# Seven Strassen products for each a/b tile pair of a feed-forward up projection, their weight pieces made by GpSimd

## The chip, the cores and the metric

The kernel runs on one core of one Trainium2 chip. The metric is the device time of one execution in microseconds. Five engines work side by side: TensorE (matmuls, PE in the profile, with its weight loads as PEld), VectorE (DVE), ScalarE (ACT), GpSimd (POOL) and SyncE (SP), which issues most DMAs. They meet only at semaphores.

## The reference

One layer of a streaming encoder on 1024 prompt frames and 32 new frames, 1056 columns in all, everything in float32. The change lies in its gated feed-forward part (`w_up` is 1024 by 5632, `w_down` 2816 by 1024):

```python
def conv_ffn(h, buf, w_up, w_dw, b_dw, w_down):
    """Gated MLP; causal depthwise conv (width 3) on the activated branch before GELU."""
    L = h.shape[1]
    up = h @ w_up
    a, b = jnp.split(up, 2, axis=-1)
    full = jnp.concatenate([buf, a], axis=1)
    conv = b_dw + sum(full[:, t:t + L] * w_dw[t] for t in range(CONV_W))
    y = (jax.nn.gelu(conv) * b) @ w_down
    return y, full[:, -(CONV_W - 1):]
...
    ffn_out, new_conv = conv_ffn(rmsnorm(x, g_ffn), conv_buf, w_up, w_dw, b_dw, w_down)
    x = x + ffn_out
```

## The kernel before

Activations lie transposed, 128 channels on the partitions and the 1056 frames along a row; a weight tile is 128 partitions by 1024 numbers, eight blocks of 128x128. To keep float32 accuracy on TensorE's fast float32 path each operand is split into a high part (rounded) and a low part (what is left), and every product is three matmuls: high x high, high x low, low x high. `three` (L520, the matmul itself is L524) issues them for one block in three chunks of 352 columns, the weights loaded anew for each matmul; `product` (L541) does so for the blocks of a tile and accumulates in three PSUM banks, one of two sets in turn.

SyncE loads the weight tiles in stream order into two buffers (`load_tile`, L426). GpSimd's `split` (L488) makes the high part (L493, the addition of a broadcast zero that rounds) and the low part (L495) of a tile, as soon as TensorE is done with the tile two before. So weights are one tile ahead.

The stages run one after the other: input projections with attention among them, gates and branches, the output projection (eight tiles, `S_OUT`), the feed-forward part, then the p embedding (`S_PLE`), its gate (`S_PGATE`) and the last norm.

In the feed-forward part the 22 tiles f of `a` and the 22 of `b` each contract eight blocks (`up`, L759), 72 matmuls. VectorE takes an `a` tile out of PSUM with the norm's factor (`ffn_a`, L1348), ScalarE starts the convolution (L972), VectorE adds its other two taps (L1359, L1362), ScalarE does the GELU; VectorE takes out `b` (L1365), multiplies (`ffn_mid`, L1376), ScalarE rounds the product (L982) and VectorE makes its low part (`ffn_lo`, L1381). Two f make a group, whose down product (`down`, L763) contracts two blocks for each of eight output tiles, 144 matmuls; VectorE adds each output tile to the residual `x_res` (`down_add`, L1391, by L1332). The order on TensorE is written out: four up tiles of a group, then the down product of the group before.

Of the kernel before, what the change touches and what calls it, by code (L numbers as in the profile page):

```python
# [20 lines left out]
ALU = mybir.AluOpType  # L21
# [43 lines left out]
S_PLE = S_FFN + 6 * GROUPS  # L65
S_PGATE = S_PLE + 2
TILES = S_PGATE + KT
# [50 lines left out]
def tile_at(s):  # L118

    if s >= S_FFN + 4 and s < S_PLE - 2:  # L120
        i = (s - S_FFN - 4) % 6
        return s - i + (0, 1, 4, 5, 2, 3)[i]
    if s >= S_FFN + 4 and s < S_PLE - 2:
        i = (s - S_FFN - 4) % 6
        return s - i + (0, 1, 4, 5, 2, 3)[i]
    if s >= S_OUT:
        return s
# [24 lines left out]
def ffn_up(f):  # L152

    return S_FFN + (f if f < 4 else 6 * (f // 4) - 2 + f % 4)


def ffn_down(g):

    return S_FFN + 4 + 6 * g + 4 if g < GROUPS - 1 else S_PLE - 2

# [45 lines left out]
def build(nc, xT, pT, w_stream, w_group, relr, g_cols, bias_cols, pool_cols, dw_cols, ckT, cv, cpoolT, cconvT,  # L206
          o_y, o_pool_p, o_pool_s, o_k, o_v, o_conv):
    ctx = ExitStack()
    with ctx:
# [22 lines left out]
        w_hi = [fixed(f"w_hi{k}", [KT * P], F32R) for k in range(2)]  # L232
        w_lo = [fixed(f"w_lo{k}", [KT * P], F32R) for k in range(2)]
        rms = fixed("rms", [T])
# [26 lines left out]
        mid_hi = at("mid_hi", [4, T], F32R, R0)  # L261
        mid_lo = at("mid_lo", [4, T], F32R, R0 + 4 * TB)
        FW = 4352
        a_row = at("a_row", [AW], F32, R0 + 8 * TB)
        conv = at("conv", [CWID], F32, R0 + 8 * TB + FW)
        gel = at("gel", [T], F32, R0 + 8 * TB + 2 * FW)
        b_row = at("b_row", [T], F32, R0 + 8 * TB + 2 * FW + TB)
        mid = at("mid", [T], F32, R0 + 8 * TB + 2 * FW + 2 * TB)
        p_raw = at("p_raw", [2, T], F32, R0 + 14 * TB)
        assert 8 * TB + 2 * FW + 3 * TB <= 14 * TB  # L270
        ple = at("ple", [KT, T], F32, R0)
        gate_sb = at("gate_sb", [T], F32, R0 + 8 * TB)
        p_hi = at("p_hi", [2, T], F32R, RU)
        p_lo = at("p_lo", [2, T], F32R, RU + 2 * TB)
        assert 4 * TB <= PAIRS * UW * 4
# [71 lines left out]
        ps_o = bank(7, P)  # L347
        ps_norm = [bank(6, CW), bank(7, CW), bank(6, CW)]
# [54 lines left out]
        x_again = [sem(f"x_again{k}") for k in range(KT)]  # L403
        conv0_done = sem("conv0_done")
# [20 lines left out]
        def _(sp):  # L425
# [54 lines left out]
            for s in range(3 * PAIRS + 8, TILES):  # L480
                load_tile(s, s % 2)
# [5 lines left out]
        def _(pool):  # L487
# [25 lines left out]
            with pool.Fori(S_JOB // 2 + 1, TILES // 2) as i:  # L513
                for k in range(2):
                    split(2 * i + k, i, k, tile_done, 2 * i + k - 1 - S_JOB)


        @block.tensor
        def _(pe):
# [229 lines left out]
            tile_ready(S_OUT)  # L749
            product((J_OUT, J_OUT - 1), 0, m_hi, m_lo, ready=(m_split, 1)).then_inc(tile_done, 1)  # L750
            tile_ready(S_OUT + 1)
            product((J_OUT + 1, J_OUT), 1, m_hi, m_lo).then_inc(tile_done, 1)
            with pe.Fori(1, KT // 2) as i:
                for k in range(2):
                    tile_ready(2 * i + k + S_OUT)
                    product((J_OUT + k, 2 * i + k + J_OUT - 1), k, m_hi, m_lo).then_inc(tile_done, 1)


            def up(job, s, k, **kw):  # L759
                tile_ready(s)  # L760
                product(job, k, h2_hi, h2_lo, **kw).then_inc(tile_done, 1)

            def down(g, job):  # L763

                pe.wait_ge(mid_split, 2 * g + 2)
                for m in range(KT):
                    k = m // 4
                    if m % 4 == 0:
                        tile_ready(ffn_down(g) + k)
                    product((job + m, job + m - 1), k, mid_hi, mid_lo, x0=2 * (g % 2), w0=2 * (m % 4), n=2  # L770
                            ).then_inc(tile_done if m % 4 == 3 else part_done, 1)

            up((J_FFN + 1, J_FFN), S_FFN, 0, ready=(h_split, KT + 1))
            norm(J_FFN, J_FFN - 1, 2 * (KT - 1))
            for n in range(1, 4):
                up((J_FFN + 1 + n, J_FFN + n), ffn_up(n), n % 2)
            for g in range(1, GROUPS):
                j = J_GROUP + 12 * (g - 1)
                for n in range(4):
                    up((j + n, j + n - 1), ffn_up(4 * g + n), n % 2)  # L780
                down(g - 1, j + 4)
            down(GROUPS - 1, J_DOWN)


# [6 lines left out]
            for m in range(KT):  # L791
                tile_ready(S_PGATE + m)
                product((J_PGATE + m, J_PGATE + m - 1), m % 2, h2_hi, h2_lo,
                        ready=(h_split, 2 * KT + 1) if m == 0 else None).then_inc(tile_done, 1)
# [6 lines left out]
        def _(act):  # L801
# [158 lines left out]
            for k in range(KT):  # L960
                act.wait_ge(evacuated, J_OUT + k + 1)
                act.activation(h2_hi[:, k, :], x_res[:, k, :], ACT.Copy, scale=g_col(1, k)).then_inc(hi_done, 1)
                square(x_res[:, k, :], KT + k)

            act.wait_ge(tile_done, S_FFN - S_JOB)
            act.dma_start(p_raw[:], pT).then_inc(p_loaded, 16)
            root(4, J_FFN, J_FFN)

            def ffn_tile(f, job):

                act.wait_ge(evacuated, job + 1)
# [3 lines left out]
                act.activation(conv_new[:, f, 2:4], a_row[:, AW - 2:AW], ACT.Copy).then_inc(conv_kept, 1)  # L975
                act.wait_ge(conv_done, f + 1)
                act.activation(gel[:, 0:SEQ], conv[:, 0:SEQ], ACT.Gelu_apprx_tanh)
                act.activation(gel[:, SEQ:T], conv[:, SEQ + 2:CWID], ACT.Gelu_apprx_tanh).then_inc(gelu_done, 1)
                act.wait_ge(mid_ready, f + 1)
                if f >= 4:  # L980
                    act.wait_ge(tile_done, ffn_down(f // 2 - 2) + 2 - S_JOB)
                act.activation(mid_hi[:, f % 4, :], mid[:], ACT.Copy).then_inc(mid_hi_done, 1)  # L982

            ffn_tile(0, J_FFN + 1)
            ffn_tile(1, J_FFN + 3)
            act.wait_ge(p_loaded, 16)
# [11 lines left out]
            root(5, J_NORM3, J_NORM3)  # L998
# [5 lines left out]
            root(6, J_NORM4, J_NORM4)  # L1004
# [538 lines left out]
```

## Time and profile before

| what | value |
|---|---|
| median of 3 runs | 1628.82 us (1628.69 to 1630.73) |
| the profiled execution's own time | 1629.12 us |
| its span in the trace | 1627.1 us |
| PE busy | 1576.9 us (97%) |
| PEld busy | 1533.3 us (94%) |
| DVE busy | 752.5 us (46%) |
| POOL busy | 558.2 us (34%) |
| ACT busy | 327.8 us (20%) |
| granted TensorE clock, mean | 0.99 |

Busy time is the time in which an engine has an instruction under way. Matmuls are pipelined, so that the distance between their starts, not the length of one, is the price of a matmul. An instruction of VectorE or GpSimd that waits for a resource after it has started counts as busy: its length against that of an undisturbed twin shows the wait. L12 is line 12 of the kernel. "x3" at the end of an instruction's row is how many were merged in it, "128x352 f32" a shape; in square brackets stands how long the engine had been idle and what released it.

### The profile page before, as it was taken

The numbers are of one execution on the slowest core, as the hardware profiler recorded it, in microseconds if no ns is written. First come the engines' busy times: TensorE is split into PE (matmuls) and PEld (weight loads), VectorE is DVE, ScalarE is ACT, GpSimd is POOL, SyncE is SP. The second block draws the span as 40 slices with busy tenths as digits, with TensorE's granted clock in tenths as the row PEclk, the third lists the DMA queues.
The fourth block names the chain that finished last, engine by engine and source line by source line (L and its number), as shares of the span: only waits on it lengthen the run. The fifth ranks groups of instructions, "written<-read, shape, count | busy, mean of one in ns | idle before, by whom it ended". The sixth has DMA issues, their size and how long they took to land.

```text
span 1627.1 us, 23324 instructions
## 1 busy us (share of the span) xinstructions
PE 1576.9 (97%) x10088; PEld 1533.3 (94%) x10088; DVE 752.5 (46%) x956; ACT 327.8 (20%) x541; POOL 558.2 (34%) x282
## 2 busy tenths in 40 slices
PE   7999999999999999999999999999999999999992
PEld 7988888889999999989999999999999999999992
DVE  7665444433231154455434444343344534467555
ACT  5025444443000021122110101001010100113211
POOL 2331311223343433334343433433333434343330
PEclk9999999999999999999999999999999999999996
DMA  6410211101111132121111111111111111111102
GB/s 236 132 37 15 83 69 40 34 27 46 46 40 52 39 111 87 52 66 39 52 39 53 39 52 39 52 40 53 39 52 39 45 47 52 40 44 49 39 14 107
DMA packets 27879, 91.11 MB, mean 56 GB/s; under 512 B 4472, under 2 KB 4480, under 8 KB 27656
## 3 DMA queue, kind: packets, MB, share of 16 engines
q1 hardware_dynamic: 24904, 79.86, 15.7%
q10 hardware_dynamic: 2880, 9.84, 1.6%
q8 instruction: 77, 1.26, 0.3%
q14 instruction: 18, 0.15, 0.0%
HBM read 83.00 MB, written 9.83 MB: 57 GB/s over the span
## 4 chain that ended last, share of the span: by engine, by line
PE 93%; DVE 3%; issue 2%; DMA 1%; ACT 1%; SPq 0%; DVEq 0%
PE ps L524 73%; PE ps L536 4%; PE ps L538 4%; PE ps L537 4%; PE ps L659 2%; PE ps L681 2%; PE ps L633 2%; DMA x_in<-xT 1%; DVE acc L1082 1%; DVE x_res L1448 1%; DVE h_lo L1022 1%; DVE rms L1114 0%; DVE rms L1037 0%; PE ps L601 0%; DVE acc L1031 0%
## 5 line engine op out<-in xcount | busy, mean ns | idle before, releaser
L493 POOL TENSOR_TENSOR w_hi<-w_raw,zero 128x1024 fp32r<-128x1024 f32 x122 | 230.8, 1892 | 1006.6 <-PE ps L524 734.0
L524 PE MATMUL ps<-h_hi,w_hi 128*128 128x352 f32 x1536 | 332.8, 325 | 6.5 <-DVE gap L1036 2.9
L524 PE MATMUL ps<-h_hi,w_lo 128*128 128x352 f32 x1536 | 331.0, 323 | 0.0
L524 PE MATMUL ps<-h_lo,w_hi 128*128 128x352 f32 x1536 | 330.7, 323 | 0.0
L495 POOL TENSOR_TENSOR w_lo<-w_raw,w_hi 128x1024 fp32r<-128x1024 f32 x122 | 325.5, 2668 | 9.6
L524 PEld LDWEIGHTS ps<-h_hi,w_hi 128*128 128x128 f32 x1536 | 261.2, 189 | 9.4 <-issue 9.4
L524 PEld LDWEIGHTS ps<-h_hi,w_lo 128*128 128x128 f32 x1536 | 263.8, 188 | 0.0
L524 PEld LDWEIGHTS ps<-h_lo,w_hi 128*128 128x128 f32 x1536 | 260.8, 188 | 0.0
L1332 DVE TENSOR_TENSOR x_res<-ps,x_res 128x1056 f32<-128x1056 f32 x96 | 120.6, 1256 | 148.2 <-PE ps L524 148.2
L536 PE MATMUL ps<-h_hi,w_hi 128*128 128x352 f32 x480 | 160.3, 334 | 10.1 <-DVE w_lo L1064 8.7
L538 PE MATMUL ps<-h_hi,w_lo 128*128 128x352 f32 x480 | 155.1, 323 | 0.0
L537 PE MATMUL ps<-h_lo,w_hi 128*128 128x352 f32 x480 | 154.8, 323 | 0.0
L524 PE MATMUL ps<-mid_hi,w_hi 128*128 128x352 f32 x528 | 114.2, 324 | 0.0
L524 PE MATMUL ps<-mid_hi,w_lo 128*128 128x352 f32 x528 | 113.8, 323 | 0.0
L524 PE MATMUL ps<-mid_lo,w_hi 128*128 128x352 f32 x528 | 113.7, 323 | 0.0
L536 PEld LDWEIGHTS ps<-h_hi,w_hi 128*128 128x128 f32 x480 | 90.8, 189 | 11.8 <-issue 8.7
L972 ACT ACTIVATE conv<-a_row,dw 128x1058 f32<-128x1058 f32 x22 | 28.0, 1274 | 357.8 <-DVE a_row L1052 357.8
L537 PEld LDWEIGHTS ps<-h_lo,w_hi 128*128 128x128 f32 x480 | 91.3, 190 | 0.2
L538 PEld LDWEIGHTS ps<-h_hi,w_lo 128*128 128x128 f32 x480 | 90.7, 189 | 0.0
L524 PEld LDWEIGHTS ps<-mid_hi,w_lo 128*128 128x128 f32 x528 | 90.7, 188 | 0.0
L524 PEld LDWEIGHTS ps<-mid_hi,w_hi 128*128 128x128 f32 x528 | 90.0, 189 | 0.0
L524 PEld LDWEIGHTS ps<-mid_lo,w_hi 128*128 128x128 f32 x528 | 89.7, 188 | 0.0
(169 smaller groups left out, 1726.0 us busy)
## 6 DMA issues: line engine op xcount, KB each, us to landing
w_raw<-w_stream SPq DMA_DIRECT2D x124, 512.0 KB, 3.6
x_in<-xT SPq DMA_DIRECT2D x8, 528.0 KB, 9.1
x_res<-xT ACTq DMA_DIRECT2D x8, 528.0 KB, 6.6
o_y<-x_res ACTq DMA_DIRECT2D x8, 528.0 KB, 2.9
bias_lines<-bias_line SPq DMA_DIRECT2D x1, 3072.0 KB
bias_sb<-bias_lines SPq DMA_DIRECT2D x4, 640.0 KB, 5.1
o_v<-vT SPq DMA_DIRECT2D x4, 272.0 KB, 2.1
o_k<-kT SPq DMA_DIRECT2D x4, 272.0 KB, 2.5
```

The source lines that it names most:

```text
L493: pool.tensor_tensor(w_hi[k][:], w_raw[k][:], zero[:].broadcast_to([P, KT * P]), ALU.add).then_inc(w_hi_done, 1)
L495: pool.tensor_tensor(w_lo[k][:], w_raw[k][:], w_hi[k][:].bitcast(F32), ALU.subtract).then_inc(w_split, 1)
L524: mm = pe.matmul(out[:, c, :], w, x[:, c * CW:(c + 1) * CW], start=first and n == 0, stop=last and n == 2)
L536: pe.matmul(out, w_hi[k][:, col], x_h, start=b == 0, stop=False)
L537: pe.matmul(out, w_hi[k][:, col], x_l, start=False, stop=False)
L538: mm = pe.matmul(out, w_lo[k][:, col], x_h, start=False, stop=b == KT - 1)
L633: mm = pe.matmul(ps_s[h][:, 0:first], qT[j % 2][rows, t * P:(t + 1) * P], kT[j % 2][rows, k0:k0 + first], start=True, stop=True)
L659: mm = pe.transpose(ps_turn(n)[:, i * P:(i + 1) * P], p_sb[h][:, b * P:(b + 1) * P], ident[:])
L681: mm = pe.matmul(ps_o[cols, :], v_tok[j % 2][:, t + 1 - nb + b, cols], pt, start=b == 0, stop=b == nb - 1)
L972: act.activation(conv[:], a_row[:, 0:CWID], ACT.Identity, bias=dw[:, f + 3 * FT:f + 3 * FT + 1], scale=dw[:, f:f + 1]).then_inc(conv0_done, 1)
L1022: dve.scalar_tensor_tensor(out=dst_lo[:, k, :], in0=x[:, k, :], scalar=g_col(which, k), in1=dst_hi[:, k, :].bitcast(F32), op0=ALU.mult, op ...
L1332: dve.tensor_tensor(by_chunk(x_res[:, m, :]), job_set(job), by_chunk(x_res[:, m, :]), ALU.add).then_inc(evacuated, 1)
```

## The change

The up projections of an a tile and the b tile of the same f are taken as one product of 2x2 blocks: outputs a and b, the contraction in two halves of four blocks, the frames in two halves of 528. Strassen's scheme makes it from seven products in place of eight. Each has one weight piece of 128x512 numbers (w11, sums or differences of halves of the two raw tiles, or w22) and one operand of 4 blocks by 528 frames, and is 4 x 3 x 2 = 24 matmuls of 264 columns. Two of them (5 and 6 in order) accumulate in PSUM onto earlier ones.

GpSimd makes the pieces alone: five sums per pair, then high and low part of all seven, in four slots of 512 numbers. The raw tiles come as four half tiles with a semaphore each. The seven operands (high and low) of the normed input are made while the output projection runs, in `OUT_ORDER`, two of them later, during the first pair. VectorE and ScalarE put a and b together from the products; VectorE then scales both rows in SBUF, where the scale was applied on the way out of PSUM before. The down product goes by 24 units of 352 columns, one bank each, with 24 additions to `x_res`. The order on TensorE, `FRAMES`, is U0 U1, then U2g D(g-1) U2g+1 for g = 1 to 9, then U20 U21 D9 D10. The feed-forward weight tiles move behind the others in the stream, and GpSimd splits the tiles of the p embedding after the last down unit. The load of p moves from ScalarE's queue to SyncE's.

```diff
+OUT_ORDER = (0, 4, 1, 5, 2, 6, 3, 7)
+REGIONS = (2, 1, 0, 3, 2, 1, 0)
+UNIT_BANKS = (4, 5, 2, 3, 6, 7, 0, 1)
+FRAMES = [("U", 0), ("U", 1)]
+for _g in range(1, GROUPS - 1):
+    FRAMES += [("U", 2 * _g), ("D", _g - 1), ("U", 2 * _g + 1)]
+FRAMES += [("U", FT - 2), ("U", FT - 1), ("D", GROUPS - 2), ("D", GROUPS - 1)]
...
+def free_unit(fr, u):
+    if u >= 8:
+        return fr.read + u - 7
+    return fr.before.read + ((4, 5, 3, 7)[u // 2] if fr.before.kind == "U" else 17 + u)
...
         @block.gpsimd
+            def slot_free(q):
+                if q < 4:
+                    pool.wait_ge(tile_done, S_FFN - 1 + q // 2 - S_JOB)
+                else:
+                    pool.wait_ge(ffn_done, piece_event(q - 4))
+            def piece_add(n, fr, i, a, b, op):
+                q = fr.piece + i
+                pool.wait_ge(half_loaded[a], 16 * n + 16)
+                pool.wait_ge(half_loaded[b], 16 * n + 16)
+                slot_free(q)
+                pool.tensor_tensor(piece_total(q), half_raw(a), half_raw(b), op).then_inc(piece_sum, 1)
+            def piece_low(q, sums, x=None):
...
+                pool.tensor_tensor(piece_hi(q), piece_total(q) if x is None else x, zero[:].broadcast_to([P, HK * P]), ALU.add
+                                   ).then_inc(piece_hi_done, 1)
+                pool.wait_ge(piece_hi_done, q + 1)
+                pool.tensor_tensor(piece_lo(q), piece_total(q) if x is None else x, piece_hi(q).bitcast(F32),
+                                   ALU.subtract).then_inc(piece_split, 1)
+            for n, fr in enumerate(FRAME):
+                q = fr.piece
+                if fr.kind == "U":
+                    piece_add(n, fr, 1, 1, 2, ALU.add)
+                    piece_low(q, (n, 1), half_raw(1))
+                    piece_add(n, fr, 2, 1, 3, ALU.add)
+                    piece_low(q + 1, up_sums(fr) + 1)
+                    piece_add(n, fr, 3, 0, 3, ALU.add)
+                    piece_low(q + 2, up_sums(fr) + 2)
+                    piece_add(n, fr, 4, 1, 0, ALU.subtract)
+                    piece_low(q + 3, up_sums(fr) + 3)
+                    piece_add(n, fr, 5, 3, 2, ALU.subtract)
+                    piece_low(q + 4, up_sums(fr) + 4)
+                    piece_low(q + 5, up_sums(fr) + 5)
+                    piece_low(q + 6, (n, 3), half_raw(3))
+                else:
+                    for i, h in enumerate(HALVES):
+                        piece_low(q + i, (n, h), half_raw(h))
+            pool.wait_ge(ffn_done, EVENTS)
+            for s in range(S_FFN, STREAM):
+                split(s, s // 2, s % 2, tile_done, s - 1 - S_JOB)
...
         @block.tensor
+            def up(f, i, ready=None):
+                fr = UP[f]
+                q = fr.piece + i
+                w_h, w_l = piece_hi(q), piece_lo(q)
+                pe.wait_ge(piece_split, q + 1)
...
+                if i == 6:
+                    pe.wait_ge(ffn_copied, 3 * f + 2)
+                elif free_product(fr, i) > 0:
+                    pe.wait_ge(ffn_read, free_product(fr, i))
+                for b in range(HK):
+                    if ready is not None:
+                        pe.wait_ge(op_split, ready[0] + ready[1] * b)
+                    col = slice(b * P, (b + 1) * P)
+                    for n, (w, x) in enumerate(((w_h, op_hi), (w_h, op_lo), (w_l, op_hi))):
+                        for c in range(2):
+                            mm = pe.matmul(region(i, c), w[:, col], x[i][:, b, c * HW:(c + 1) * HW],
+                                           start=b == 0 and n == 0 and i not in (4, 5),
+                                           stop=b == HK - 1 and n == 2, skip_group_check=i in (4, 5))
+                mm.then_inc(ffn_done, 1)
...
         @block.vector
+            def scale_b(f):
+                own(f, 7)
+                dve.tensor_tensor(b_row[f % 2][:], b_row[f % 2][:], rms[:], ALU.mult).then_inc(b_ready, 1)
+            def scale_a(f):
+                dve.tensor_copy(a_row[:, SEQ + 2:SEQ + 4], conv_hist[:, f, :])
+                own(f, 6)
+                dve.tensor_tensor(a_row[:, SAMPLE_A:AW], a_row[:, SAMPLE_A:AW], rms[:, SEQ:T], ALU.mult)
+                dve.tensor_tensor(a_row[:, 2:2 + SEQ], a_row[:, 2:2 + SEQ], rms[:, 0:SEQ], ALU.mult).then_inc(a_ready, 1)
...
+            def up_frame(f, pending):
+                if pending is not None:
+                    ffn_conv(pending)
+                read_3(f)
+                read_5(f)
+                if pending is not None:
+                    ffn_mid(pending)
+                    ffn_lo(pending)
+                read_2(f)
+                read_3_6(f)
+                read_5_7(f)
+                read_4(f)
+                scale_a(f)
+                scale_b(f)
+            def down_frame(g, pending):
+                for u in range(UNITS):
+                    down_add(g, u)
+                    if pending is not None:
+                        if u == 2:
+                            ffn_conv(pending)
+                        if u == 5:
+                            ffn_mid(pending)
+                        if u == 8:
+                            ffn_lo(pending)
```

## Rows read from the trace of the kernel before

**Rows 1.** Windows, feed-forward stretch: us; PE, PEld, DVE, ACT, POOL busy; clock; DMA
```profile
694.80:1468.70 773.90, 771.12 (x4758) 770.19 (x4759) 353.87 (x299) 97.98 (x146) 303.74 (x132) 1.00 0.16 47
```

**Rows 2.** Timeline of PE in an up tile: start, us, instruction
```profile
900.63 0.65 PE L524 MATMUL ps<-h_hi,w_hi 128*128 128x352 f32 x3
...
901.60 0.65 PE L524 MATMUL ps<-h_hi,w_lo 128*128 128x352 f32 x3
```

**Rows 3.** Timeline of POOL where the feed-forward part begins
```profile
694.82 1.89 POOL L493 TENSOR_TENSOR w_hi<-w_raw,zero 128x1024 fp32r<-128x1024 f32 x1 [7.29 <-PE ps L524]
...
708.06 1.89 POOL L493 TENSOR_TENSOR w_hi<-w_raw,zero 128x1024 fp32r<-128x1024 f32 x1 [8.87 <-PE ps L524]
...
723.16 1.89 POOL L493 TENSOR_TENSOR w_hi<-w_raw,zero 128x1024 fp32r<-128x1024 f32 x1 [10.77 <-PE ps L524]
```

**Rows 4.** Timeline of POOL and of DVE in one pair, POOL's rows first
```profile
899.94 2.40 POOL L495 TENSOR_TENSOR w_lo<-w_raw,w_hi 128x1024 fp32r<-128x1024 f32 x1
909.62 1.89 POOL L493 TENSOR_TENSOR w_hi<-w_raw,zero 128x1024 fp32r<-128x1024 f32 x1 [7.29 <-PE ps L524]
911.59 3.30 POOL L495 TENSOR_TENSOR w_lo<-w_raw,w_hi 128x1024 fp32r<-128x1024 f32 x1
...
900.78 2.66 DVE L1359 SCALAR_TENSOR_TENSOR conv<-a_row,dw,conv 128x1058 f32<-128x1058 f32 x1 [1.41 <-ACT conv L972]
...
910.87 1.76 DVE L1376 TENSOR_TENSOR mid<-gel,b_row 128x1056 f32<-128x1056 f32 x1
```

**Rows 5.** Groups by line and shape: busy us, mean ns of one, idle before
```profile
L1332 DVE TENSOR_TENSOR x_res<-ps,x_res 128x1056 f32<-128x1056 f32 x96 | 120.6, 1256 | 148.2 <-PE ps L524 148.2
L1359 DVE SCALAR_TENSOR_TENSOR conv<-a_row,dw,conv 128x1058 f32<-128x1058 f32 x22 | 57.2, 2598 | 31.1 <-ACT conv L972 31.1
L1362 DVE SCALAR_TENSOR_TENSOR conv<-a_row,dw,conv 128x1058 f32<-128x1058 f32 x22 | 29.1, 1322 | 0.8
L1092 DVE TENSOR_TENSOR vT<-ps,rms 128x352 f32<-128x352 f32 x12 | 6.3, 525 | 20.7 <-PE ps L538 20.6
L1052 DVE TENSOR_TENSOR a_row<-ps,rms 128x32 f32<-128x32 f32 x22 | 4.0, 181 | 0.0
L972 ACT ACTIVATE conv<-a_row,dw 128x1058 f32<-128x1058 f32 x22 | 28.0, 1274 | 357.8 <-DVE a_row L1052 357.8
L982 ACT ACTIVATE mid_hi<-mid 128x1056 fp32r<-128x1056 f32 x22 | 23.9, 1087 | 193.2 <-DVE mid L1376 193.2
```

**Rows 6.** Timeline of PEld: six loads for 128-column matmuls, and the next load
```profile
303.16 0.64 PEld L659 LDWEIGHTS ps<-ident,p_sb 128*128 128x128 f32 x6 [0.76 <-issue]
303.77 0.19 PEld L536 LDWEIGHTS ps<-h_hi,w_hi 128*128 128x128 f32 x1
```

**Rows 7.** Timeline of POOL: two tiles without a wait, and two small instructions
```profile
1.32 0.29 POOL L500 TENSOR_SCALAR_AFFINE_SELECT ident<-ident 128x128 f32<-128x128 f32 x1 [0.24 <-POOL ident L498]
...
1.59 0.10 POOL L506 MEMSET inv_cnt<- 128x1 f32 x1
...
173.51 1.89 POOL L493 TENSOR_TENSOR w_hi<-w_raw,zero 128x1024 fp32r<-128x1024 f32 x1 [34.46 <-DMA w_raw<-w_stream]
175.48 2.37 POOL L495 TENSOR_TENSOR w_lo<-w_raw,w_hi 128x1024 fp32r<-128x1024 f32 x1
177.80 1.90 POOL L493 TENSOR_TENSOR w_hi<-w_raw,zero 128x1024 fp32r<-128x1024 f32 x1
```

**Rows 8.** DMA issues: count, KB each, median us from issue to landing
```profile
ck_sb<-ckT SPq DMA_DIRECT2D x4, 256.0 KB, 2.6
```

**Rows 9.** Timeline of PE behind a hole in the p embedding
```profile
1476.59 0.75 PE L524 MATMUL ps<-p_hi,w_hi 128*128 128x352 f32 x3 [1.86 <-DVE ple L1432]
...
1477.71 1.08 PE L524 MATMUL ps<-p_hi,w_lo 128*128 128x352 f32 x3
...
1479.47 1.08 PE L524 MATMUL ps<-p_lo,w_hi 128*128 128x352 f32 x3
```

**Rows 10.** Windows, two of those us: behind POOL's (x0) the granted clock
```profile
1478.00:1480.00 2.00, 2.00 (x8) 2.00 (x8) 0.86 (x1) 1.08 (x1) 0.00 (x0) 0.50 0.00 0
```

More of the change, by code:

```diff
@@ L118, in tile_at @@
 def tile_at(s):
[L120 to L125, printed above, removed]
+    if s >= S_FFN:
+        return s + FFN_TILES
     if s >= S_OUT:
-        return s
+        return S_OUT + OUT_ORDER[s - S_OUT]
     if s >= S_GATE:
@@ L746, in _ @@
                     branches(step)
[L749 to L756, printed above, removed]
@@ L773, in _ @@
[L773 to L782, printed above, removed]
+            for k in range(KT):
+                tile_ready(S_OUT + k)
+                product((J_OUT + k, J_OUT + k - 1), k % 2, m_hi, m_lo, ready=(m_split, 1) if k == 0 else None
+                        ).then_inc(tile_done, 1)
@@ new lines, in norm2, with down @@
+            def norm2(c, out):
+                pe.wait_ge(acc_done, 2 * (KT - 1))
+                pe.matmul(out, ones[:], acc[:, c * CW:(c + 1) * CW], start=True, stop=True).then_inc(norm_done, 1)
+            def down(g):
+                fr = DOWN[g]
+                pe.wait_ge(mid_split, 2 * g + 2)
+                for u in range(UNITS):
+                    m, c = u // CH, u % CH
+                    q = fr.piece + m // 2
+                    if u % (2 * CH) == 0:
+                        pe.wait_ge(piece_split, q + 1)
+                    pe.wait_ge(ffn_read, free_unit(fr, u))
+                    for b in range(2):
+                        col = slice((2 * (m % 2) + b) * P, (2 * (m % 2) + b + 1) * P)
+                        x_h, x_l = (x[mid_slot(2 * g + b)][:, c * CW:(c + 1) * CW] for x in (mid_hi, mid_lo))
+                        pe.matmul(unit_bank(u), piece_hi(q)[:, col], x_h, start=b == 0, stop=False)
+                        pe.matmul(unit_bank(u), piece_hi(q)[:, col], x_l, start=False, stop=False)
+                        mm = pe.matmul(unit_bank(u), piece_lo(q)[:, col], x_h, start=False, stop=b == 1)
+                    mm.then_inc(ffn_done, 1)
@@ new lines, in _ @@
+            up(0, 0, ready=(3, 5))
+            up(0, 1, ready=(4, 5))
+            up(0, 2, ready=(5, 5))
+            up(0, 3)
+            pe.wait_ge(ffn_copied, 2)
+            norm2(0, bank(0, CW))
+            norm2(1, bank(1, CW))
+            up(0, 4)
+            pe.wait_ge(ffn_read, 3)
+            norm2(2, bank(6, CW))
+            up(0, 5, ready=(22, 2))
+            pe.wait_ge(root_done, 5)
+            up(0, 6, ready=(21, 2))
+            pe.wait_ge(root_done, 6)
+            for fr in FRAME[1:]:
+                if fr.kind == "U":
+                    for i in range(PRODUCTS):
+                        up(fr.n, i)
+                else:
+                    down(fr.n)
@@ L1384, in down_ready @@
+            pending = 0
+            for fr in FRAME[1:]:
+                if fr.kind == "U":
+                    up_frame(fr.n, pending)
+                    pending = fr.n
+                else:
+                    down_frame(fr.n, pending)
+                    pending = None
             def down_ready(m, s, parts):
```

474 lines of the change are left out of this document (351 added, 123 removed).

## The prediction

> **What bounds the kernel now.** First the busy table of the feed-forward stretch, from the end of the last output-projection tile to the end of the last down tile [rows 1]: 773.9 us of the 1627.1 us span, TensorE busy in 771.1 of them at full clock, GpSimd in 303.7, VectorE in 353.9. So TensorE sets the time there, and the others have room. The timeline of TensorE gives the price of its work: six matmuls of 352 columns from 900.63 to 901.60, 161.6 ns each [rows 2], where 352 columns at 2.4 GHz alone would be 146.7. One up tile is 72 of them, 11.65 us, an a/b pair 23.3 and a down group (144) also 23.3. 22 pairs and 11 groups are 768 us, and the other 6 are mostly the start, where two tiles take 13.24 and 15.10 us in place of 11.65 [rows 3].
>
> Then the rows that decide this case, VectorE beside GpSimd [rows 4]. GpSimd's low part begins at 899.94 and ends at 902.34; VectorE's convolution step begins at 900.78 and takes 2.66 us, where its twin without a neighbour takes 1.32 [rows 5]: it got through only after GpSimd was done. At 910.87 it is the other way round: VectorE's product waits out the high part (to 911.51), then GpSimd's low part takes 3.30 instead of 2.40. So an instruction of VectorE with two inputs in SBUF and one of GpSimd exclude each other for their length. Additions that read PSUM don't take part: 96 of 1056 elements average 1256 ns [rows 5]. Today this costs nothing, as GpSimd is idle 60% of the stretch.
>
> **The change part by part.** *Matmuls.* A pair becomes 7 products of 24 matmuls of 264 columns, 168 in place of 144. 264 columns are 110.0 ns at 2.4 GHz, the lower bound. Upper bound: six weight loads with their 128-column matmuls pass in 0.61 us, 102 ns each [rows 6], and the straight line from there to 161.6 ns at 352 gives 138. I take the 14.9 ns over the column time that 352 shows, since both sizes reload weights for each matmul: 125 ns. A product is then 3.0 us and a pair 21.0 (18.5 to 23.2) against 23.3. If that were all, 22 pairs would give back 50 us.
>
> *GpSimd.* A pair had two tiles, each a high and a low instruction of 1024 elements, 4.29 us from start to start [rows 7]; now it has 5 sums and 7 high/low pairs of 512. I take half the time plus 0.10 us an instruction, the price of a GpSimd instruction on a single column [rows 7]. High 0.95+0.10, hand-over 0.08, low 1.19+0.10, overlap 0.05 back: 2.36 us a piece. A sum, a two-input instruction like the low part, 1.19+0.10+0.08 = 1.37. Per pair 5 x 1.37 + 7 x 2.36 = 23.4 us, before 8.6. Bounds: no fixed price (1.27 and 2.16) and 0.29, a 128-column instruction as a whole [rows 7] (1.56 and 2.74).
> The Trainium skill, GPSIMD Engine Reference, section "Elementwise — side-by-side cycle accounting", has 4497 ns for such an addition of 2048 elements; with 2.37 at 1024 here that would be an estimated 0.25 us fixed, and some 3 us more for each two-pair run below. No row has 512 elements.
>
> *VectorE.* With two SBUF inputs per pair: both scalings (a in 32 and 1024 elements, b), two convolution steps, the product (two pieces), the low part: about 0.18+1.25+1.25+2.64+0.18+1.25+1.25 = 8.0 us (at prices of those that met no GpSimd [rows 5]), bounds 7.4 (overlap of neighbours off) and 8.0. Reading the products from PSUM adds ten instructions, 528 elements between 0.52 and 1.26, so 0.70 [rows 5]: 5.5 us that GpSimd doesn't feel.
>
> *Two pairs in a row (U U).* The order is U U U, then D U U eight times, D U U U, D D. There are four piece slots, and a sum is made one piece ahead, so it waits for the slot four pieces back. When D ends, GpSimd has two pieces of the next pair and the sum of the third; the rest, 8 sums and 12 pieces, 8 x 1.37 + 12 x 2.36 = 39.3 us, has to be made while TensorE needs a piece every 3.0 us. Slots don't hold it there. VectorE takes the shared way for one pair's 8.0 us meanwhile (the other's falls into D), and the last product follows the last piece: 39.3 + 8.0 + 3.0 = 50.3 us, against 42.0 that TensorE needs and 46.5 before: 3.8 lost, eight times, 30. Bounds: 36.0+7.4+2.6 = 46.0 and 45.4+8.0+3.3 = 56.7.
>
> *The last run, U U U:* 13 sums and 19 pieces (62.6), two pairs' VectorE time (16.0), 3.0: 81.6 against 69.8, 12 lost (5 to 22).
>
> *The first run.* TensorE has finished the output projection; the last residual has to pass add, sum, high and low before product 0 can end (about 5 us, as 1.26 + three of 0.70 + waits). Products 5 and 6 need the late operands, 16 instructions of 528 on VectorE in turn with GpSimd (1.1 us each with waits, 18) between its reads (5); after the 8.5 of the residual that is 31, and with the last product 34.5. Then U U with two pairs' VectorE time: 39.3 + 16.0 + 3.0 = 58. Together 92.8 against 69.8 + 5.0 of stalls now: 18 lost (11 to 27).
>
> *Down groups.* Their matmuls stay. VectorE now has 24 additions of 352 (0.45 from start to start, 10.8), the pending pair's convolution, product and low part (5.3) and the scalings (2.7), with ScalarE's 1.27 and 1.09 between [rows 5], 19 us of 23.3. Queued in order: the scalings wait in turn with GpSimd's last two down pieces (to 6.9 us), three additions, two convolution steps (to 12.0), and only then the addition that frees unit 11's bank, which TensorE wants at 10.7; the product does the same to unit 14. By that schedule 4 us are lost, without waits none: I take 3, in ten groups 30 (0 to 50).
>
> *Ends.* GpSimd may split the next stage's first tile only when all feed-forward matmuls are done, 4.3 us [rows 7] with nothing to cover it: 4 (3 to 6). Costed at nothing: half tiles of 256 KB land in 2.6 us [rows 8], and three of four are free 7 us before they are wanted; the fourth is wanted 3.7 us after it is free. ScalarE's added copies and highs: it was busy 98 us of 774 [rows 1]. The output projection: 10.6 us of VectorE (four of 1.26, eight of 0.70) plus 8.6 of GpSimd per two tiles of 23.3.
>
> Sum: 30 + 12 + 18 + 30 + 4 = 94 us slower. The profiled execution took 1629.1 (span 1627.1 and 2.0 around it), 0.3 above the median: 1723. All lower bounds together give 1644, all upper ones 1815.
>
> **The rivals.** *Matmuls decide (the other side).* If 512-element pieces of GpSimd let VectorE through, or most of VectorE's time falls into gaps, a U U costs TensorE's 42: 4.5 won eight times, 7 in the last run, about 2 lost in the first, none in D, 4 at the end: 1592. It decides once the remainder of a U U is under 39 us; the rows have 39.3 for GpSimd alone, and the first convolution step, which meets a low part in nearly every one of its 22 turns, averages 2598 ns against 1322 of the second [rows 5], both against it. *VectorE is starved.* If GpSimd keeps the way from one instruction to the next, VectorE gets in only at the 0.08 us hand-over behind a sum or a high. It has 13.6 us a pair; eight waits of over 1.45 us make it longer than GpSimd's 25. With 1.8 a pair is 28: 5.7 on each U U's 50.3, and the D schedule loses 3 more: 46 + 12 + 12 + 30 over the forecast, 1823. For it: a low part followed by a high shows no gap at all (177.80 in [rows 7]). Against: the product at 910.87 was let in behind one instruction. *The clock falls.* After 1.9 us without a matmul TensorE ran at a granted 0.50, 293 ns a matmul (1.2 GHz) in place of 161.6 [rows 9, 10]. Waiting for pieces leaves 0.6 us holes after each product, and longer ones where VectorE's scalings come together. One such fall costs some nine matmuls, 1.2 us; two per pair are 53: 1776. The Trainium skill, TensorE: Matmul & The Clock Gate, section "HAM oscillation — how this bites in real kernels", says that waits between bursts return the clock to half each time; the row agrees for one hole, and none here shows a row of small ones. *It doesn't get cheaper matmuls at all* (138 ns): a pair of 23.2 still lies under GpSimd's 25, and the time is 1726, the forecast's.
>
> **How the numbers follow.** Forecast (GpSimd and VectorE's shared way sets U runs) 0.67, starved 0.10, clock 0.09, matmuls decide 0.10, a near balance of the terms 0.04. The likeliest gives 1723; the range runs from 1640 to 1805, the bounds of the unknown prices with the clock case inside and the faster and starved ones left out. A measurement tells 0.2% (3 us) from nothing: faster 0.11, same 0.04, slower 0.85.
>
> **What would show it.** Right: TensorE's matmuls of 264 columns 125 ns apart, with idle before products released by GpSimd's low part; GpSimd above 85% busy in U U and its idle only in D; low parts of VectorE and GpSimd lengthened by one another; U U near 50 us, D near 26. Wrong: TensorE back to back through U (then a pair is 21), or idle released by VectorE's reads, or a granted clock near 0.5 through U.

## The result: 2.9% slower, by half of what the prediction had

The changed kernel takes 1677.19 us (median of 4 runs, 1674.96 to 1679.36) against 1629.78 (4 runs, 1628.69 to 1631.47): a ratio of 1.0291, with an interval of 1.0276 to 1.0305. The prediction had 1723 us and a range from 1640 to 1805. Direction and range held; the loss is 47 us where 94 were forecast. The profiled execution took 1679.36 us, with a span of 1677.6.

The page's first part, each engine's busy time in the span:

```profile
PE 1547.3 (92%) x10616; PEld 1493.5 (89%) x10616; DVE 956.7 (57%) x1415; ACT 382.0 (23%) x637; POOL 960.0 (57%) x656
```

TensorE is busy 29.6 us less than before, though it has still the largest share. Where the time went only the stages tell. First the busy table of the feed-forward stretch, which answers [rows 1], then of one run of two pairs (U U) and of the down group behind it. Columns: start and end, length, then PE, PEld, DVE, ACT and POOL busy with the number of records, the granted clock, the share of the DMA engines, GB/s.

```profile
696.75:1520.69 823.94, 739.97 (x5289) 727.63 (x5287) 551.15 (x741) 147.84 (x231) 705.30 (x506) 0.97 0.14 44
1030.00:1078.82 48.82, 43.40 (x337) 42.76 (x337) 22.97 (x30) 7.06 (x12) 47.40 (x36) 0.97 0.15 48
1078.82:1101.92 23.10, 23.10 (x146) 23.08 (x145) 21.73 (x34) 3.73 (x6) 15.78 (x11) 1.00 0.13 38
```

The stretch grew from 773.9 to 823.9 us. GpSimd went from 303.7 us busy to 705.3; TensorE, busy in all but 3 us before, now stands still for 84. The two lower rows show where: in U U GpSimd is busy for 47.40 of 48.82 us and TensorE waits 5.42; in the down group TensorE waits for nothing and GpSimd is busy for two thirds of it.

The waits of TensorE in the changed kernel (what waits and for whom: us in total, how often, the longest):

```profile
PE ps L956 <- POOL w_lo L676: 67.0, 38, 3.3
...
PE ps L708 <- POOL w_lo L628: 5.6, 1, 5.6
PE ps L956 <- DVE op_lo L1643: 5.1, 2, 3.1
PE ps L964 <- ACT b_row L1214: 3.9, 1, 3.9
...
PE ps L979 <- DVE x_res L1787: 1.2, 1, 1.2
```

The first row is the forecast's own sign, idle ahead of products released by GpSimd's low part. The second is the first tile of the p embedding. The third and fourth belong to the first pair. The last one is all that the eleven down groups wait for VectorE.

TensorE's timeline gives the price of a matmul and shows the holes in the second pair of that U U (start, length, engine, line, instruction; in brackets the idle before it and what ended it):

```profile
1030.24 0.40 PE L956 MATMUL ps<-op_lo,w_hi 128*128 128x264 f32 x2
...
1032.68 0.40 PE L956 MATMUL ps<-op_hi,w_lo 128*128 128x264 f32 x2
...
1058.73 0.51 PE L956 MATMUL ps<-op_hi,w_hi 128*128 128x264 f32 x2 [2.16 <-POOL w_lo L676]
...
1064.35 0.52 PE L956 MATMUL ps<-op_hi,w_hi 128*128 128x264 f32 x2 [2.41 <-POOL w_lo L676]
...
1065.27 0.64 PE L956 MATMUL ps<-op_hi,w_hi 128*128 128x264 f32 x2
1065.71 0.64 PE L956 MATMUL ps<-op_lo,w_hi 128*128 128x264 f32 x2
...
1069.92 0.52 PE L956 MATMUL ps<-op_hi,w_hi 128*128 128x264 f32 x2 [0.85 <-POOL w_lo L676]
```

From 1030.24 to 1032.68 lie 20 matmuls: 122 ns each, where 352 columns took 161.6 [rows 2]. A product is 2.94 us, a pair 20.6. Behind the hole of 2.41 us the spacing is 220 ns (0.44 us for two at 1065.27) at a granted clock of 0.50, the lower level (1.2 GHz), as in [rows 9, 10].

GpSimd's timeline in the same U U, first undisturbed, then beside VectorE:

```profile
1049.53 1.29 POOL L663 TENSOR_TENSOR w_sum<-w_raw,w_raw 128x512 f32<-128x512 f32 x1
1050.77 1.04 POOL L673 TENSOR_TENSOR w_hi<-w_sum,zero 128x512 fp32r<-128x512 f32 x1
1051.89 1.29 POOL L676 TENSOR_TENSOR w_lo<-w_sum,w_hi 128x512 fp32r<-128x512 f32 x1
1053.14 1.31 POOL L663 TENSOR_TENSOR w_sum<-w_raw 128x512 f32<-128x512 f32 x1
1054.42 2.02 POOL L673 TENSOR_TENSOR w_hi<-w_sum,zero 128x512 fp32r<-128x512 f32 x1
1056.52 2.16 POOL L676 TENSOR_TENSOR w_lo<-w_sum,w_hi 128x512 fp32r<-128x512 f32 x1
1058.64 2.30 POOL L663 TENSOR_TENSOR w_sum<-w_raw,w_raw 128x512 f32<-128x512 f32 x1
1060.90 2.06 POOL L673 TENSOR_TENSOR w_hi<-w_sum,zero 128x512 fp32r<-128x512 f32 x1
...
1064.25 2.37 POOL L663 TENSOR_TENSOR w_sum<-w_raw,w_raw 128x512 f32<-128x512 f32 x1
...
1067.70 2.17 POOL L676 TENSOR_TENSOR w_lo<-w_sum,w_hi 128x512 fp32r<-128x512 f32 x1
```

And VectorE's timeline there (the long scalings, the two convolution steps, the product, the low part):

```profile
1053.23 2.31 DVE L1754 TENSOR_TENSOR a_row<-a_row,rms 128x1024 f32<-128x1024 f32 x1
1055.46 2.10 DVE L1747 TENSOR_TENSOR b_row<-b_row,rms 128x1056 f32<-128x1056 f32 x1
1057.48 2.32 DVE L1760 SCALAR_TENSOR_TENSOR conv<-a_row,dw,conv 128x1058 f32<-128x1058 f32 x1
1059.83 2.23 DVE L1763 SCALAR_TENSOR_TENSOR conv<-a_row,dw,conv 128x1058 f32<-128x1058 f32 x1
...
1064.26 1.21 DVE L1772 TENSOR_TENSOR b_row<-conv,b_row 128x1024 f32<-128x1024 f32 x1
1066.70 2.04 DVE L1778 TENSOR_TENSOR mid_lo<-b_row,mid_hi 128x1056 fp32r<-128x1056 f32 x1 [1.22 <-ACT mid_hi L1267]
```

A sum is 1.25 us from start to start, a piece (high and low) 2.37: five sums and seven pieces are 22.8 us, more than the 20.6 of TensorE. Where VectorE's six long instructions with two inputs in SBUF come, the two engines take turns, one instruction each, the same exclusion as in [rows 4]: six GpSimd instructions are 0.98, 0.87, 1.00, 1.02, 1.07 and 0.88 us longer than their undisturbed twins, 5.8 us per U U.

### The profile page after: what moved, and what is told of

Its sections match the earlier page's. It is cut to its first block, busy times and chain, and to the rows that moved or that the text cites. A ratio compares the mean times of both kernels' runs of the same rounds, so it can differ in the third digit from the quotient of the medians.

```text
span 1677.6 us, 25619 instructions
## 1 busy us (share of the span) xinstructions
PE 1547.3 (92%) x10616; PEld 1493.5 (89%) x10616; DVE 956.7 (57%) x1415; ACT 382.0 (23%) x637; POOL 960.0 (57%) x656
## 4 chain that ended last, share of the span: by engine, by line
PE 61%; POOL 24%; DVE 7%; DMA 3%; issue 3%; ACT 1%; SPq 0%; POOLq 0%; DVEq 0%
PE ps L708 26%; POOL w_lo L676 9%; POOL w_hi L673 8%; POOL w_sum L663 7%; PE ps L956 5%; PE ps L979 4%; PE ps L981 4%; PE ps L980 4%; PE ps L720 4%; PE ps L722 4%; PE ps L721 4%; DMA w_raw<-w_stream 3%; PE ps L843 2%; PE ps L865 2%; PE ps L817 1%
## 5 line engine op out<-in xcount | busy, mean ns | idle before, releaser
L956 PE MATMUL ps<-op_hi,w_hi 128*128 128x264 f32 x1232 | 264.1, 297 | 72.1 <-POOL w_lo L676 67.0
L956 PEld LDWEIGHTS ps<-op_hi,w_hi 128*128 128x128 f32 x1232 | 199.8, 196 | 81.5 <-POOL w_lo L676 75.4
L956 PE MATMUL ps<-op_lo,w_hi 128*128 128x264 f32 x1232 | 258.0, 292 | 0.0
L956 PE MATMUL ps<-op_hi,w_lo 128*128 128x264 f32 x1232 | 257.9, 292 | 0.0
L956 PEld LDWEIGHTS ps<-op_lo,w_hi 128*128 128x128 f32 x1232 | 198.6, 195 | 0.0
L956 PEld LDWEIGHTS ps<-op_hi,w_lo 128*128 128x128 f32 x1232 | 198.1, 195 | 0.0
L720 PE MATMUL ps<-h_hi,w_hi 128*128 128x352 f32 x480 | 160.6, 335 | 11.5 <-DVE w_lo L1358 9.4
L722 PE MATMUL ps<-h_hi,w_lo 128*128 128x352 f32 x480 | 155.7, 324 | 0.0
L721 PE MATMUL ps<-h_lo,w_hi 128*128 128x352 f32 x480 | 155.4, 324 | 0.0
L628 POOL TENSOR_TENSOR w_lo<-w_raw,w_hi 128x1024 fp32r<-128x1024 f32 x56 | 147.6, 2636 | 4.4
L708 PE MATMUL ps<-h_hi,w_hi 128*128 128x352 f32 x480 | 104.3, 325 | 3.7 <-DVE gap L1330 1.5
```

What stands on the lines that cost most here:

```text
L628: pool.tensor_tensor(w_lo[k][:], w_raw[k][:], w_hi[k][:].bitcast(F32), ALU.subtract).then_inc(w_split, 1)
L708: mm = pe.matmul(out[:, c, :], w, x[:, c * CW:(c + 1) * CW], start=first and n == 0, stop=last and n == 2)
L720: pe.matmul(out, w_hi[k][:, col], x_h, start=b == 0, stop=False)
L721: pe.matmul(out, w_hi[k][:, col], x_l, start=False, stop=False)
L722: mm = pe.matmul(out, w_lo[k][:, col], x_h, start=False, stop=b == KT - 1)
L956: mm = pe.matmul(region(i, c), w[:, col], x[i][:, b, c * HW:(c + 1) * HW], start=b == 0 and n == 0 and i not in (4, 5), stop=b == HK - 1 a ...
```

## The experiments

The theory (A): in U runs GpSimd's own 22.8 us a pair and VectorE's turns on the shared way set the time, so that taking work from either brings TensorE to its own 41 us a U U. The rivals: (B) GpSimd's own work alone sets it and VectorE's turns are lost in its gaps; (C) VectorE's own chain of reads, scalings and convolution sets it; (D) falls of TensorE's clock behind the small holes make most of the loss. For the run without down pieces in hand, A and B stand for two theories of the down groups, as its forecast says. All runs below share the kernel before, 1629.1 us.

**High parts on ScalarE.** From the third frame on ScalarE rounds the high parts, and its other work of a pair is put in a new order around them; GpSimd keeps the sums and the low parts. Nothing is left out.

```diff
+ACT_FRAME = 2
+ACT_PIECE = FRAME[ACT_FRAME].piece
...
         @block.gpsimd
+                if q < ACT_PIECE:
...
+                    pool.wait_ge(piece_hi_done, q + 1)
+                else:
+                    pool.wait_ge(piece_hi_act, q + 1 - ACT_PIECE)
...
         @block.scalar
+            def high(n, i):
...
+                act.activation(piece_hi(q), x, ACT.Copy).then_inc(piece_hi_act, 1)
```

> ScalarE makes the high parts of all feed-forward pieces from the third frame on; GpSimd keeps the five sums and the low parts. Theory A (GpSimd's instructions and VectorE's with two SBUF inputs take turns, and their sum sets each run of up pairs): GpSimd's time per pair falls from 5 x 1.25 + 7 x 2.37 = 22.8 us to 5 x 1.25 + 7 x 1.3 = 15.4, with VectorE's 8 under TensorE's 168 x 122.3 ns = 20.6; a U U falls from 48.8 to 41 to 42 us, the last run from 77.4 to 62 to 63, the first by some 8; 85 us less than the changed kernel's 1677, so 1585 to 1605, faster than the kernel before. Theory C (VectorE's own chain of reads, scalings and convolution sets the runs): VectorE's work is untouched, so 1660 to 1680. Theory D (falls of the clock after small holes make most of the loss): between the two, with a granted clock still under 0.98.

Measured: 1598.53 us (1596.76 to 1602.5), ratio 0.9813 (0.9795 to 0.9832), in the range of A and outside that of C. The busy table of one U U and of the down group behind it:

```profile
870.74:912.33 41.59, 41.50 (x337) 41.17 (x337) 22.00 (x30) 15.02 (x26) 33.96 (x23) 1.00 0.18 59
912.33:935.43 23.10, 23.10 (x146) 23.10 (x145) 20.55 (x34) 6.26 (x10) 7.42 (x6) 1.00 0.10 33
```

GpSimd has 34.0 us of work left, with VectorE's turns in it, and TensorE is busy throughout, at full clock. The eight U U take about 41.6 us each: this is the stage of the prediction's rival in which the matmuls decide, 42.0 by its sum. GpSimd's high parts were what kept the kernel from it. By itself the run doesn't tell A from B. ScalarE rounds a piece in 0.63 us, and TensorE never waits for it:

```profile
887.07 0.63 ACT L1289 ACTIVATE w_hi<-w_sum 128x512 fp32r<-128x512 f32 x1 [3.27 <-POOL w_sum L666]
```

The Trainium skill, Perfetto Trace Analysis, section "Optimizing Scalar/DVE Operations", says that some of a saturated VectorE's work may be given to ScalarE, and that moving it between VectorE and GpSimd, which share a read port, might not help. Here it was GpSimd that was full, and giving its work to ScalarE gained 79 us against the changed kernel; no run here moves work between VectorE and GpSimd.

**VectorE's long instructions made short.** Both long scalings, the two convolution steps and the product work on 32 columns only, so the feed-forward result is left incomplete. The low part of the product stays whole.

```diff
-                dve.tensor_tensor(b_row[f % 2][:], b_row[f % 2][:], rms[:], ALU.mult).then_inc(b_ready, 1)
+                dve.tensor_tensor(b_row[f % 2][:, 0:32], b_row[f % 2][:, 0:32], rms[:, 0:32], ALU.mult).then_inc(b_ready, 1)
...
-                dve.tensor_tensor(b[:, 0:SEQ], conv[:, 0:SEQ], b[:, 0:SEQ], ALU.mult).then_inc(mid_ready, 1)
+                dve.tensor_tensor(b[:, 0:32], conv[:, 0:32], b[:, 0:32], ALU.mult).then_inc(mid_ready, 1)
```

> Left out: both scalings, both convolution taps and the product on VectorE run on 32 columns only, so the feed-forward output is not the reference's. VectorE's two-input time per pair falls from about 8.0 us to 1.25 and some 0.2 an instruction. Theory A: GpSimd's remainder of a U U, 8 x 1.25 + 12 x 2.37 = 38.4 us, then runs nearly alone; a U U is 42 to 44 us in place of 48.8, the last run 65 to 69 in place of 77.4, the first 7 to 14 less: 1590 to 1620. Theory B (GpSimd's rate alone): a U U stays at 48 to 49 and the time at 1665 to 1677. Theory C: falls as well, but the holes before products are then released by VectorE's reads in the changed kernel, which its waits don't show.

Measured: 1617.67 us (1615.13 to 1617.9), ratio 0.9924 (0.9907 to 0.994). One U U:

```profile
872.25:915.63 43.38, 42.15 (x339) 41.29 (x338) 18.83 (x30) 6.95 (x12) 41.95 (x36) 1.00 0.16 50
```

GpSimd does the same 36 instructions in 41.95 us instead of 47.40, and U U falls from 48.8 to 43.4 (43.4 to 44.0 over the eight), as A has it. So B falls: the five shortened instructions had cost GpSimd 5.4 us per U U (4.9 by the single rows above, without the low part's turn), and the whole kernel 60 us. What is left is GpSimd with the low part's one turn: TensorE still waits for it 39 times, 21.5 us in all, 67.0 in the changed kernel. D is out by the changed kernel itself, where one U U ran at full clock throughout and still took 48.26 us:

```profile
812.79:861.05 48.26, 42.11 (x338) 41.26 (x337) 24.14 (x30) 6.95 (x12) 46.83 (x36) 1.00 0.14 46
```

**More of VectorE's work, with and without the shared way.** Eight instructions on 264 and 232 columns by turns in the first pair after each of nine down groups, once with both inputs in SBUF, once with one of them in PSUM.

```diff
+                for i in range(4 if f % 2 and 1 < f < 20 else 0):
+                    for a, x in zip(a_right[0:2], of_right(product_out(1))[0:2]):
+                        dve.tensor_tensor(a, a, a, ALU.max).then_inc(dose, 1)
...
+                        dve.scalar_tensor_tensor(out=a, in0=x, scalar=0.0, in1=a, op0=ALU.mult, op1=ALU.add).then_inc(dose, 1)
```

Two inputs in SBUF:

> Nine pairs (f = 3, 5, ..., 19, the first of each run behind a down group) get eight more VectorE instructions each that change nothing (the maximum of 264 or 232 numbers with themselves, two SBUF inputs), put where VectorE idles 5.8 us. Theory A: each takes the shared way from GpSimd for about 0.3 us, 2.4 us a run, nine runs: 18 to 27 us slower than the changed kernel (1695 to 1704). Theory B (GpSimd's own rate alone sets the runs, VectorE's turns are hidden): 0 to 4 us slower. Theory C: VectorE idles there, so 0 to 5.

One input in PSUM:

> The same eight instructions at the same place with one input in PSUM (0 times a product plus the row itself), as long on VectorE. Theory A: they don't take the shared way, 0 to 4 us slower than the changed kernel. Theory C (any VectorE time at this place costs): the same as the dose with two SBUF inputs.

Measured: 1687.89 us (1685.98 to 1688.95) with both in SBUF, 10.7 more than the changed kernel; 1677.27 (1674.47 to 1677.89) with one in PSUM, no more at all. That only the first kind costs anything is as A has it, and not as B or C have it. The size is not: 10.7 where A had 18 to 27. GpSimd beside the eight instructions:

```profile
1038.74 1.36 POOL L677 TENSOR_TENSOR w_lo<-w_sum,w_hi 128x512 fp32r<-128x512 f32 x1
1040.05 1.45 POOL L664 TENSOR_TENSOR w_sum<-w_raw,w_raw 128x512 f32<-128x512 f32 x1
1041.46 1.23 POOL L674 TENSOR_TENSOR w_hi<-w_sum,zero 128x512 fp32r<-128x512 f32 x1
```

The eight themselves, with both inputs in SBUF:

```profile
1038.47 9.67 DVE L1719 TENSOR_TENSOR a_row<-a_row 128x264 f32<-128x264 f32 x8 [2.09 <-PE ps L957]
```

and with one in PSUM:

```profile
1035.48 3.06 DVE L1719 SCALAR_TENSOR_TENSOR a_row<-ps,a_row 128x264 f32<-128x264 f32 x8 [2.10 <-PE ps L957]
```

Each of the short ones waits until GpSimd's instruction is over, so that eight take 9.67 us where 3.06 would do; GpSimd loses 0.07, 0.16 and 0.19 us to the three shown, against 0.87 to 1.07 to a long one. VectorE's reads of PSUM stand behind the eight in its queue, and TensorE now waits for them too:

```profile
PE ps L957 <- POOL w_lo L677: 46.4, 20, 3.4
PE ps L957 <- DVE a_row L1722: 16.2, 9, 1.8
```

In all that is not more than before: 62.6 us, against 67.0 for GpSimd alone in the changed kernel. What grew is the time at the lower clock: the mean granted clock of the profiled execution is 0.967, where the changed kernel's is 0.976. Five of the eight U U take 48.9 us, as in the changed kernel; three take 50.1 to 50.6, at a granted clock of 0.90 to 0.93 where the five have 0.97. One of the three:

```profile
1177.29:1227.86 50.57, 45.66 (x338) 45.20 (x337) 32.75 (x38) 7.06 (x12) 48.07 (x36) 0.90 0.15 46
```

So the exclusion is the expected one, and only instructions that take part in it cost anything. How the 10.7 us divide among GpSimd's small losses, VectorE's late reads and the clock is not shown: two of the four runs had the same mean clock as two with PSUM inputs, 0.973, and were still some 10 us slower.

**No down pieces in hand.** GpSimd starts the pieces of a down group only when TensorE is done with what stands before it.

```diff
                 else:
+                    pool.wait_ge(ffn_done, fr.event)
                     for i, h in enumerate(HALVES):
```

> The changed kernel, but GpSimd starts a down group's pieces only when the up run before it is finished on TensorE; its work stays the same, only the two pieces it had ready when a down group began are taken away. This asks why down groups cost nothing where 30 us were forecast. Theory A (the two pieces in hand are the reason: GpSimd is done with the down pieces before VectorE comes to the pending pair's convolution and product): each down group loses the first piece, 2.4 us, and after it VectorE's convolution and product meet GpSimd again and banks come free late, 0 to 3 us more; 25.5 to 28.5 us a group (23.1 in the changed kernel), 20 to 50 us in all, 1697 to 1727. Theory B (VectorE's order of work in a down group has room whatever GpSimd does): the first piece alone, no idle released by VectorE's additions, 25.5 us a group, 1697 to 1703.

Measured: 1722.33 us (1716.33 to 1724.73), ratio 1.0563 (1.0536 to 1.0589), in the range of A, but not by A's mechanism. TensorE's timeline at one down group:

```profile
1169.22 0.63 PE L980 MATMUL ps<-mid_hi,w_hi 128*128 128x352 f32 x1 [2.56 <-issue]
1169.65 0.50 PE L981 MATMUL ps<-mid_lo,w_hi 128*128 128x352 f32 x1
1169.94 0.50 PE L982 MATMUL ps<-mid_hi,w_lo 128*128 128x352 f32 x1
```

Each of the eleven groups waits 2.56 us for its first piece, 28.2 us in all, and for nothing else: no bank comes late, as B has it, though B's time (1697 to 1703) is missed too. Most of the rest is the clock. Behind this hole matmuls stand 293 ns apart for some 20 matmuls, then 161, with a mean granted clock of 0.88 over the group; six of the nine middle groups take 24.4 to 26.0 us, the other three 23.2. Over the nine that is 8.9 us more than in the changed kernel; the up runs, the first run and the last two groups give another 6. VectorE in a group without the clock's fall, which began at 944.25:

```profile
951.95 1.98 DVE L1764 SCALAR_TENSOR_TENSOR conv<-a_row,dw,conv 128x1058 f32<-128x1058 f32 x1
953.85 1.37 DVE L1788 TENSOR_TENSOR x_res<-ps,x_res 128x352 f32<-128x352 f32 x3
```

Both convolution steps met GpSimd here, and the first addition behind them, which frees unit 11's bank, was over some 10.1 us into the group, with unit 11 due at 10.7. But VectorE had gained the 2.56 us of the hole as a lead, so the run doesn't tell whether the order would hold without it: it shows that down groups lose nothing to banks, not by how much they miss it in general.

**High parts on ScalarE and an earlier split for the p embedding.** The tiles behind the feed-forward part change buffers, so that the first of them goes where the last down group's first half has been.

```diff
-                load_tile(s, s % 2)
+                load_tile(s, (s + 1) % 2)
...
-            pool.wait_ge(ffn_done, EVENTS)
+            pool.wait_ge(ffn_done, piece_event(PIECES - 3))
             for s in range(S_FFN, STREAM):
+                if s == S_FFN + 1:
+                    pool.wait_ge(ffn_done, EVENTS)
-                split(s, s // 2, s % 2, tile_done, s - 1 - S_JOB)
+                split(s, s // 2, (s + 1) % 2, tile_done, s - 1 - S_JOB)
...
-                product((J_PLE + m, J_PLE + m - 1), m // 4, p_hi, p_lo, w0=2 * (m % 4), n=2
+                product((J_PLE + m, J_PLE + m - 1), 1 - m // 4, p_hi, p_lo, w0=2 * (m % 4), n=2
...
-                product((J_PGATE + m, J_PGATE + m - 1), m % 2, h2_hi, h2_lo,
+                product((J_PGATE + m, J_PGATE + m - 1), (m + 1) % 2, h2_hi, h2_lo,
```

> The kernel in which ScalarE makes the high parts (1598.5 us), and in which the first tile of the p embedding goes to the other weight buffer, which half of the last down group leaves free, so that GpSimd splits it beside the last down units. If the 5.6 us hole ahead of the p embedding is GpSimd's split alone, as the wait in the trace has it, 1591 to 1595, with at most 1.5 us of idle left there. If the last additions to the residual or the split of p end nearly as late, 1596 to 1599.

Measured: 1593.48 us (1591.75 to 1597.64), ratio 0.9782 (0.976 to 0.9803), the fastest here, 2.2% under the kernel before. The hole ahead of the p embedding is down from 5.6 us to

```profile
1437.31 0.75 PE L716 MATMUL ps<-p_hi,w_hi 128*128 128x352 f32 x3 [1.25 <-DVE x_res L1831]
```

which waits for the last addition to the residual. That settles the prediction's term for the ends: it was GpSimd's split, 5.6 us where 4 were forecast.

## Why the prediction was right in kind and double in size

The stages, from the first matmul of each to that of the next; before and forecast are the prediction's own numbers (before has its pairs in another order, so its U rows are the same number of pairs, with the stalls at the start in the first):

| stage | before | forecast | measured | loss forecast | loss measured |
|---|---|---|---|---|---|
| first run, U U U | 74.8 | 92.8 | 92.95 | 18 | 18 |
| eight U U, each | 46.5 | 50.3 | 48.8 (48.25 to 50.34) | 30 | 18 |
| last run, U U U | 69.8 | 81.6 | 77.4 | 12 | 8 |
| nine down groups between, each | 23.3 | 26.3 | 23.3 | 27 | 0 |
| the last two down groups | 46.6 | 49.6 | 48.1 | 3 | 1.5 |
| the p embedding's first tile | | | 5.6 | 4 | 5.6 |

The prediction had ten of the eleven down groups lose 3 us each, 30 together. The measured column adds to 51 us; the spans differ by 50.5.

**Matmuls** (125 ns forecast): 122 ns. Right, and nearer to the value taken than to either bound. With that a U U could take 41 us, and the first experiment shows 41.6.

**GpSimd** (a sum 1.37, a piece 2.36): 1.25 and 2.37. The sum was too dear by the 0.08 us of hand-over, which does not occur between a sum and the high part behind it, and a little more. Per U U that is 0.9 us. The estimate beside the sum, some 3 us more for each two-pair run, came out too high by its own working: it takes 0.25 us of fixed time for each of 20 two-input instructions in place of the 0.10, but half of a 1024-element time already holds half of that. It comes to 0.5 us, and 1.31 us for a sum, whose rows show 1.29.

**VectorE's turns** (8.0 us per U U): 5.8. This is the term that was mis-sized in U U. The exclusion is there and VectorE gets in behind every single GpSimd instruction, so the rival in which it starves is out. But a long VectorE instruction of 1.21 to 1.32 us costs GpSimd 0.97 on average, and the short ones next to nothing.

**What comes last in U U** (the last product behind the last piece, 3.0 us): not quite. The last two pieces have no sum between them and come 2.4 us apart, faster than TensorE's 2.94. The piece that binds is the twelfth of fourteen (the wait of 0.85 us at 1069.92), and three products follow it. So the sum is 0.3 (start) + 8 x 1.25 + 10 x 2.37 + 5.8 + 3 x 2.94 = 48.6, against 48.8 measured. The three corrections are -0.9, -2.2 and +1.1, with 0.3 for the start: 50.3 becomes 48.6. In the last run three products follow the last wait too, and the same terms, with 13 sums, 17 pieces and twice 5.8, give 77.3 against 77.4 measured.

**The first run** (92.8): 92.95, but by two errors that cancel. The first pair ends at 734.60, 37.85 us after its start, where 34.5 was forecast: TensorE waits 3.1 us for the residual's low part, 1.4 for a piece and 3.9 for ScalarE's copy of b, which the forecast didn't have, ahead of the norm's matmuls. The U U behind it takes 55.1 us where 58 were forecast, which fits the cheaper turns of VectorE; its terms were not measured one by one.

**Down groups** (3 us each): nothing, and this is the step that failed, 28.5 of the 43 us by which the sum was too high. VectorE in the group at 1078.82:

```profile
1080.43 1.22 DVE L1754 TENSOR_TENSOR a_row<-a_row,rms 128x1024 f32<-128x1024 f32 x1
1081.56 2.35 DVE L1747 TENSOR_TENSOR b_row<-b_row,rms 128x1056 f32<-128x1056 f32 x1
...
1085.14 2.17 DVE L1760 SCALAR_TENSOR_TENSOR conv<-a_row,dw,conv 128x1058 f32<-128x1058 f32 x1
1087.35 1.32 DVE L1763 SCALAR_TENSOR_TENSOR conv<-a_row,dw,conv 128x1058 f32<-128x1058 f32 x1
1088.58 1.38 DVE L1787 TENSOR_TENSOR x_res<-ps,x_res 128x352 f32<-128x352 f32 x3
```

and GpSimd:

```profile
1078.04 1.29 POOL L676 TENSOR_TENSOR w_lo<-w_raw,w_hi 128x512 fp32r<-128x512 f32 x1
...
1082.77 2.05 POOL L673 TENSOR_TENSOR w_hi<-w_raw,zero 128x512 fp32r<-128x512 f32 x1
1084.90 1.30 POOL L676 TENSOR_TENSOR w_lo<-w_raw,w_hi 128x512 fp32r<-128x512 f32 x1
```

The schedule of the prediction is there in the right order, but its times leave room for a wait at each of VectorE's four long instructions, and here two of the four wait (2.35 and 2.17 us; the others take 1.22 and 1.32). GpSimd has only two down pieces left when the group begins and is done 7.4 us into it. So the scalings end at 5.1 us instead of 6.9, the convolution at 9.8 instead of 12.0, and the addition at 10.3, 0.4 ahead of unit 11 at 10.7. A term that was a difference of two near times was taken at 3 us with a lower bound of 0, and that bound was the answer. That the two pieces in hand are the cause is argued from this timeline; the run that took them away also gave VectorE a lead, and so leaves it open.

**Costed at nothing.** The half tiles cost nothing: GpSimd's sums and pieces never wait for a DMA. In the waits of GpSimd in the changed kernel the sums wait for TensorE's slots alone, 68.4 of 87.8 us in down groups:

```profile
POOL w_sum L663 <- PE ps L981: 68.4, 27, 7.1
```

**The clock.** It does fall, as that rival had it: some 15 matmuls at 220 ns behind the hole at 1064.35, with the mean over the stretch at 0.97. But a fall ahead of the binding piece only makes TensorE wait less for that piece, since GpSimd sets when the run ends. It cost its full price where nothing behind it was late, as in the down groups of the run without pieces in hand, and in the one U U of 50.34 us, where a second fall came behind the last wait and cost the 1.5 us by which that run is longer.

**Matmuls decide.** The prediction gave 39.0 us as what the remainder of a U U must fall under, with GpSimd's own 39.3 against it. GpSimd's own was 38.4, and 39.4 with the low part's one turn in the run with VectorE's long instructions made short. That is at the edge of the rule, as the prediction had it, and gives 42.4 with one product behind it. Measured was 43.4, where fourteen products at 2.94 are 41.2: there the thirteenth piece binds, with two products behind it, and 0.3 + 8 x 1.25 + 11 x 2.37 + 1.0 + 2 x 2.94 = 43.3.

## What to carry to other kernels

A change that saves the busiest engine a tenth of its work in one part and doubles another's there is decided by the other engine in its densest stretch, not by its share of the span: here 57% busy over the whole, and 97% in the runs that lose the time. When two engines exclude one another, count only the long instructions that really meet, and look for the last item that comes later than the one before it is used up; that one binds, with all the work behind it, and it need not be the last of all. Before a scheme is dropped for its cost on one engine, see whether a third, off the shared way, can take a part: ScalarE's 0.63 us for the high part turned 2.9% of loss into 1.9% of gain, and 2.2% with the earlier split.

## What the hardware showed that was not expected

So the engines meet at more than semaphores: an instruction of VectorE with two inputs in SBUF and one of GpSimd take turns strictly, and the price is uneven. Of 1.2 to 1.3 us of VectorE GpSimd loses 0.87 to 1.07; of a short one on 264 or 232 columns at most 0.19 in the stretch shown, while that short one waits most of a GpSimd instruction, 1.21 us each in place of 0.38 with one input in PSUM (9.67 and 3.06 for eight). The Trainium skill, SBUF — State Buffer, section "SBUF: two separate sides", calls the shared port pair an exclusive lock that whichever starts first holds for the whole instruction. The order of turns agrees; for the lengths, the rows show that GpSimd loses about a quarter of a microsecond less than VectorE's instruction takes alone.
